# A hybrid attention, retention and expert layer: x loaded in column pieces and transposed raw, input projection in unequal blocks, experts in teams of four with 32 slots

**Profile.** The page is one execution under the profiler, slowest core; times in us unless marked ns, Lnnn a source line. Parts: engine busy times, 40 slices in busy tenths (PEclk is TensorE's granted clock), DMA queues, the critical chain, the costliest instruction groups (busy, mean ns, idle before and its releaser), DMA issues.

```text
span 1456.8 us, 17365 instructions
## 1 busy us (share of the span) xinstructions
PE 1381.3 (95%) x6665; PEld 777.1 (53%) x6665; DVE 494.2 (34%) x671; ACT 324.6 (22%) x513; POOL 61.0 (4%) x47
## 2 busy tenths in 40 slices
PE   4999999999998799999999999999999999999996
PEld 3888888888887443443434434334344343443432
DVE  5455977544754231131211311213113121131113
ACT  4445554555543010110101101011010010110100
POOL 1000035500100000000000000000000000000000
PEclk9999999999999899999999999999999999999999
DMA  7553544444655599999999999999999999999993
GB/s 271 191 176 132 186 160 142 158 162 148 231 173 214 213 405 422 421 423 422 421 422 422 422 422 422 422 422 422 422 422 422 423 422 422 421 423 422 422 422 161
DMA packets 94965, 482.51 MB, mean 331 GB/s; under 512 B 7609, under 2 KB 36289, under 8 KB 45265
## 3 DMA queue, kind: packets, MB, share of 16 engines
q1 hardware_dynamic: 94176, 478.84, 82.2%
q0 software_dynamic: 752, 3.18, 0.7%
HBM read 479.89 MB, written 2.10 MB: 331 GB/s over the span
## 4 chain that ended last, share of the span: by engine, by line
PE 80%; DMA 14%; DVE 3%; ACT 2%; issue 1%; SPq 0%; ACTq 0%; DVEq 0%; POOLq 0%
PE ps L1348 24%; DMA ring<-w_dram 13%; PE ps L1382 9%; PE ps L1110 9%; PE ps L1112 8%; PE ps L1111 8%; PE ps L1331 8%; PE ps L1311 8%; DVE w_lo L682 1%; ACT flat L630 1%; PE ps L1126 1%; DMA flat<-norm_g_dram 1%; ACT flat L618 1%; PE ps L1398 1%; DVE buf_a L665 0%
## 5 line engine op out<-in xcount | busy, mean ns | idle before, releaser
L1348 PE MATMUL ps<-ring,flat 128*64 128x512 f32 x2048 | 448.6, 593 | 23.0 <-DMA ring<-w_dram 22.0
L1348 PEld LDWEIGHTS ps<-ring,flat 128*64 128x64 f32 x2048 | 150.9, 137 | 315.5 <-issue 315.5
L1043 DVE TENSOR_TENSOR xs<-xs,ps 128x512 f32<-128x512 f32 x136 | 93.4, 687 | 486.9 <-PE ps L1331 465.0
L682 DVE TENSOR_TENSOR w_lo<-ring,w_hi 128x964 fp32r<-128x964 f32 (+2 forms) x144 | 180.7, 1276 | 148.1 <-ACT w_hi L428 147.5
L1110 PE MATMUL ps<-w_hi,zT_hi 128*128 128x482 f32 (+2 forms) x576 | 224.7, 390 | 5.3 <-DVE w_lo L682 5.3
L1382 PE MATMUL ps<-ring,flat 128*64 128x512 f32 x1024 | 224.0, 595 | 1.0 <-ACT flat L630 0.2
L1111 PE MATMUL ps<-w_lo,zT_hi 128*128 128x482 f32 (+2 forms) x576 | 222.1, 386 | 0.0
L1112 PE MATMUL ps<-w_hi,zT_lo 128*128 128x482 f32 (+2 forms) x576 | 222.0, 385 | 0.0
L428 ACT CAST w_hi<-ring 128x964 fp32r<-128x964 f32 (+2 forms) x144 | 142.8, 1015 | 116.4 <-PE ps L1112 116.2
L1382 PEld LDWEIGHTS ps<-ring,flat 128*64 128x64 f32 x1024 | 72.1, 137 | 142.8 <-issue 137.8
L626 ACT ACTIVATE flat<-ps 128x512 f32<-128x512 f32 x16 | 9.6, 597 | 558.8 <-PE ps L1348 558.8
(11 more groups left out here) (183 smaller groups left out, 518.5 us busy)
## 6 DMA issues: line engine op xcount, KB each, us to landing
ring<-w_dram SPq DMA_DIRECT2D x384, 1024.0 KB, 15.1
ring<-w_in_dram SPq DMA_DIRECT2D x52, 964.0 KB, 4.8
ring<-w_out_dram SPq DMA_DIRECT2D x16, 1024.0 KB, 5.0
ring<-w_in_dram SPq DMA_DIRECT2D x4, 940.0 KB, 4.8
xs<-x_dram SPq DMA_DIRECT2D x2, 1024.0 KB, 7.0
flat<-norm_g_dram POOLq DMA_DIRECT2D x2, 1024.0 KB, 8.2
out_dram<-xs SPq DMA_DIRECT2D x4, 512.0 KB, 2.6
const<-consts_dram POOLq DMA_DIRECT2D x1, 576.0 KB, 10.9
```

What stands on the lines that cost most here:

```text
L682: V.tensor_tensor(split(w_lo, u), raw(u), split(w_hi, u).bitcast(F32), ALU.subtract).then_inc(lo_done, 1)
L1043: V.tensor_tensor(xo, xo, ps[:, 3 - s % 2, :], ALU.add).then_inc(added, 1)
L1348: last = mm(ps[half, m // 2, :], h_e[:, c, half], w[m][:, cc * NB:(cc + 1) * NB], start=(c == 0), stop=(c == C - 1))
```

**Starting point.**

| what | value |
|---|---|
| median of 3 runs | 1459.16 us (1456.6 to 1461.06) |
| the profiled execution's own time | 1458.88 us |
| its span | 1456.8 us |
| TensorE busy | 1381.3 us (95%) |
| VectorE busy | 494.2 us (34%) |
| ScalarE busy | 324.6 us (22%) |
| DMA traffic | 482.51 MB, mean 331 GB/s |
| chain that ended last | PE 80%, DMA 14%, DVE 3%, ACT 2% |
| x load, two transfers of 1 MB | 7.0 us from issue to landing |
| gather of 128 slots (L1311) | 7.36 us a pair |

**Computes.**

```python
h = rms_norm(x, norm1_g)
proj = h @ w_in                                   # (256, 2048) @ (2048, 6736)
attn_out = dsa_attention(aq, ak, av, iq, ik, iw)  # index scores choose 64 keys a token, 8 heads
ret_out  = silu(rg) * rms_norm(retention(rotate(rq), rotate(rk), rv), ret_norm_g)
x = x + concatenate([attn_out, ret_out]) @ w_out  # (2048, 2048)
h2 = rms_norm(x, norm2_g)
# top group of four, then the top two of its eight experts; all experts' weights are read
a, b = h2 @ w1[e], h2 @ w3[e]                     # 32 x (2048, 512)
x = x + sum_e comb[:, e] * ((silu(a) * b) @ w2[e])  # 32 x (512, 2048)
```

**Change tried.** x is loaded in four column pieces and transposed without the gain; the gain is loaded as 16 rows, transposed into a column, and applied as a scale when the transposed x is split. The identity is loaded by itself, and the sum of squares and its root come after units 5 to 7. The input projection's blocks follow the boundaries of its parts: the index part in 512, 304 and 288 columns, the rest in eleven blocks of 512. The experts have 32 slots each and go in eight teams of four, each with 48 chunks.

```diff
-BLOCKS = 14
-BW = 2 * -(-IN_WIDTH // (2 * BLOCKS))
-SLOTS = 64
-PAIRS = EXPERTS // 2
+IN_BLOCKS = ([(IQ, NB), (IQ + NB, 304), (IQ + NB + 304, 288)] + [(AQ, NB), (AQ + NB, NB), (AK, NB)]
+             + [(RQ + i * NB, NB) for i in range(8)])
+SLOTS = 32
+TEAM = P // SLOTS
+TEAMS = EXPERTS // TEAM
+X_PARTS = 4
-PAIR_CHUNKS = 24
+UP_CHUNKS, DOWN_CHUNKS = 8 * TEAM, 4 * TEAM
+TEAM_CHUNKS = UP_CHUNKS + DOWN_CHUNKS
...
-        w_in_v = w_in.rearrange("l (p c) n -> (l p) c n", c=C)
+        w_in_v = w_in.rearrange("l (c p) n -> p (l c) n", p=P)
...
-            sp.dma_start(xs[:, 0, :], x_v[0]).then_inc(x_in[0], 16)
-            sp.dma_start(xs[:, 1, :], x_v[1]).then_inc(x_in[1], 16)
+            load_x(0)
+            sp.dma_start(ident, consts[:, IDENT:IDENT + P]).then_inc(ident_in, 16)
+            sp.dma_start(g_rows[:, :], norm1_g.rearrange("l (c p) -> (l c) p", p=P)).then_inc(g1_in, 16)
             for q in range(UNITS // 2):
+                if q == 1:
+                    for i in range(1, X_PARTS):
+                        load_x(i)
...
-            pool.dma_start(g_row, norm1_g.partition_broadcast(P)...).then_inc(g1_in, 16)
...
+            def round_z(k):
+                act.wait_ge(z_turned, k + 1)
+                for c in (2 * k, 2 * k + 1):
+                    nc.scalar.activation(zT_hi[:, c * 256:(c + 1) * 256], ps[:, k, c % 2 * 256:(c % 2 + 1) * 256],
+                                         ACT.Copy, scale=g_col[:, c:c + 1]).then_inc(zT_hi_done, 1)
...
             for u in range(UNITS):
+                if u < 8:
+                    round_z(u)
                 round_unit(u)
+                if u in (5, 6):
+                    for i in range(X_PARTS):
+                        act.wait_ge(x_in[i], 16)
+                    square_x(u - 5)
...
-            for th in range(TH):
-                v.wait_ge(x_in[th], 16)
-                gained(g_row, th, 0, P)
+            def rest_z(k):
+                v.wait_ge(zT_hi_done, 2 * k + 2)
+                for c in (2 * k, 2 * k + 1):
+                    V.scalar_tensor_tensor(zT_lo[:, c * 256:(c + 1) * 256], ps[:, k, c % 2 * 256:(c % 2 + 1) * 256],
+                                           g_col[:, c:c + 1], zT_hi[:, c * 256:(c + 1) * 256].bitcast(F32),
+                                           ALU.mult, ALU.subtract).then_inc(zT_lo_done, 1)
...
-            pe.wait_ge(z_done, TH)
-            turn_z()
+            for k in range(8):
+                turn_x(k)
...
-                    w = [landed_now(it, 4 * q + m) for m in range(4)]
-                    for cc in range(4):
-                        c = 4 * q + cc
-                        for m in range(4):
-                            half = slice(SLOTS * (m % 2), SLOTS * (m % 2 + 1))
-                            last = mm(ps[half, m // 2, :], h_e[:, c, half], w[m][:, cc * NB:(cc + 1) * NB],
-                                      start=(c == 0), stop=(c == C - 1))
-                    last.then_inc(ring_used, 4)
+                    for up in range(2):
+                        w = [landed_now(it, (2 * q + up) * TEAM + m) for m in range(TEAM)]
+                        for cc in range(4):
+                            c = 4 * q + cc
+                            for m in range(TEAM):
+                                part = slice(SLOTS * m, SLOTS * (m + 1))
+                                last = mm(ps[part, up, :], h_e[:, c, part], w[m][:, cc * NB:(cc + 1) * NB],
+                                          start=(c == 0), stop=(c == C - 1))
+                        last.then_inc(ring_used, TEAM)
...
-                    w = [landed_now(it, 16 + 2 * j + m) for m in range(2)]
+                    w = [landed_now(it, UP_CHUNKS + TEAM * j + m) for m in range(TEAM)]
                     for n in range(4):
-                        for m in range(2):
+                        for m in range(TEAM):
...
-                    last.then_inc(ring_used, 2)
+                    last.then_inc(ring_used, TEAM)
```

More of the change, by code:

```diff
@@ L52 @@
 NB = 512
-BLOCKS = 14
-BW = 2 * -(-IN_WIDTH // (2 * BLOCKS))
-SLOTS = 64
-PAIRS = EXPERTS // 2
+IN_BLOCKS = ([(IQ, NB), (IQ + NB, 304), (IQ + NB + 304, 288)] + [(AQ, NB), (AQ + NB, NB), (AK, NB)]
+             + [(RQ + i * NB, NB) for i in range(8)])
+BLOCKS = len(IN_BLOCKS)
+SLOTS = 32
+TEAM = P // SLOTS
+TEAMS = EXPERTS // TEAM
 PASSES = SEQ // SLOTS
 SENT, HIDDEN, OFF = -3.0e38, -1.0e38, -1.0e30
-ORDER = [3, 4, 5, 0, 1, 2] + list(range(6, BLOCKS))
 BLOCK_UNITS = 8
@@ L119, in build @@
         gr_col = sb("gr_col", [P, HEADS])
+        g_rows = sb("g_rows", [C, P])
+        g_col = sb("g_col", [P, C])
         ps = ctx.enter_context(nc.psum_tensor("ps", [P, 8, 512], F32))
@@ L198, in build @@
         landed = [sem(f"landed{i}") for i in range(RING)]
-        x_in = [sem("x_in0"), sem("x_in1")]
-        const_in, g1_in, gains_in = sem("const_in"), sem("g1_in"), sem("gains_in")
+        x_in = [sem(f"x_in{i}") for i in range(X_PARTS)]
+        ident_in, const_in, g1_in, gains_in = sem("ident_in"), sem("const_in"), sem("g1_in"), sem("gains_in")
+        g_turned, g_ready = sem("g_turned"), sem("g_ready")
         ret_gain_in, g2_in, router_in = sem("ret_gain_in"), sem("g2_in"), sem("router_in")
@@ L215, in build @@
         eps_set = sem("eps_set")
[L216 removed]
+        index_ready, rotated = sem("index_ready"), sem("rotated")
         bank_full, act_freed, dve_freed = sem("bank_full"), sem("act_freed"), sem("dve_freed")
@@ L269, in block_cols @@
         def block_cols(pos):
-            col = ORDER[pos] * BW
-            return col, min(BW, IN_WIDTH - col)
+            return IN_BLOCKS[pos]
         def unit(u):
@@ L318, in chunk, with team @@
             def chunk(k, number):
[L320 to L329, removed]
+                m = k % TEAM
+                if k < UP_CHUNKS:
+                    q, up = k // (2 * TEAM), k // TEAM % 2
+                    return (w3_v if up else w1_v)[bass.ds(number * TEAM + m, 1), q]
+                q = (k - UP_CHUNKS) // TEAM
+                return w2_v[bass.ds(number * TEAM + m, 1), :, q * 2048:(q + 1) * 2048]
+            def team(it, number):
+                for k in range(TEAM_CHUNKS):
+                    sp.wait_ge(ring_used, it * TEAM_CHUNKS + (k - RING + 1))
                     load(k, chunk(k, number))
@@ L344, in _ @@
                 load(k, chunk(k, 0))
-            for k in range(RING, PAIR_CHUNKS):
+            for k in range(RING, TEAM_CHUNKS):
                 sp.wait_ge(ring_used, k - RING + 1)
                 load(k, chunk(k, 0))
-            with sp.Fori(1, PAIRS) as it:
-                pair(it, it)
+            with sp.Fori(1, TEAMS) as it:
+                team(it, it)
             sp.wait_ge(flag_ready, 1)
@@ L353, in _ @@
                 with sp.Fori(1, PASSES) as pass_:
-                    with sp.Fori(0, PAIRS) as number:
-                        pair(pass_ * PAIRS + number, number)
-                store(8 * (PASSES * PAIRS + 1))
+                    with sp.Fori(0, TEAMS) as number:
+                        team(pass_ * TEAMS + number, number)
+                store(8 * (PASSES * TEAMS + 1))
             with sp.Else():
-                store(8 * (PAIRS + 1))
+                store(8 * (TEAMS + 1))
             sp.wait_ge(stored, 16 * 4)
@@ L413, in _, with square_x @@
             act.wait_ge(eps_set, 1)
-            for th in range(TH):
-                act.wait_ge(x_in[th], 16)
+            nc.scalar.activation(st[:, RSTD:RSTD + 1], st[:, EPS_AT:EPS_AT + 1], ACT.Sqrt).then_inc(warmed, 1)
+            act.wait_ge(g_turned, 1)
+            nc.scalar.copy(g_col[:, :], ps[:, 7, 0:C]).then_inc(g_ready, 1)
+            act.wait_ge(g_ready, 1)
+            def round_z(k):
[3 more added lines that the diff above has]
+                                         ACT.Copy, scale=g_col[:, c:c + 1]).then_inc(zT_hi_done, 1)
+            def square_x(th):
                 nc.scalar.activation(buf_b[:, th * D:(th + 1) * D], xs[:, th, :], ACT.Square,
                                      accum_out=st[:, SSQ + th:SSQ + th + 1]).then_inc(ssq_done, 1)
[L418 to L422, removed]
             def round_unit(u):
@@ L433, in evacuate @@
                 act.wait_ge(unit_used, BLOCK_UNITS * (pos + 1))
[L434 to L437, removed]
                 for th in range(TH):
@@ L506, in copy_zT @@
                     nc.scalar.copy(zT_part(nb, th), ps[:, 6 + th, :].rearrange("p (c t) -> p c t", c=4)).then_inc(zT_copied, 1)
-            act.wait_ge(rstd_ready, 1)
             for u in range(UNITS):
+                if u < 8:
+                    round_z(u)
                 round_unit(u)
+                if u in (5, 6):
+                    for i in range(X_PARTS):
+                        act.wait_ge(x_in[i], 16)
+                    square_x(u - 5)
+                if u == 7:
+                    act.wait_ge(ssq_done, TH)
+                    act.wait_ge(warmed, 1)
```

(119 more changed lines are left out.)

23 lines of the change are left out of this document (11 added, 12 removed).

**Outcome.** New time over old: 0.9769, so faster.

The changed kernel took 1425.05 us (median of 4 runs, 1424.78 to 1426.16) against 1459.13 us before (4 runs, 1456.6 to 1461.06): ratio 0.9769, 95% interval 0.9752 to 0.9786, 34.1 us less. The forecast was 1430 us in a range of 1420 to 1442.

A forecast was written before the change was run, and what follows sets the result against it. TensorE was taken to bound the projections after a late first matmul, and the DMA weight stream the expert stage. Start 15, blocks 0, early edge 5, end 12, clock 3 back: 1459 - 15 - 5 - 12 + 3 = 1430 us, range 1420 to 1442.

The forecast's parts named there:

- The start: Up to the first projection product: broadcast and multiply go, TensorE is the limit from there, about 15 us reach the end.
- the moment of that product: First projection product: last x piece lands near 10.5 us, two transposed pairs follow, product starts near 12.5 us, before 27.43.
- The blocks: Projection blocks: same number of matmuls and same columns, so a gain of 0.
- the stream is the floor: Expert stage: DMA queues bound it at 422 GB/s; 402.7 MB of weights need 954 us whatever TensorE does.
- the stream's restart and the early stalls: Start of expert stage: first ring slots come free some 3.5 us earlier and early stalls shrink, about 5 us.
- the end: Behind the weight stream, which stops near 1429 us: 28 us after it shrink to about 16, 12 us less.
- the 3 us for the clock: Tail: TensorE now idles between chunks, so its clock may fall and give 3 us back.
- four 32-column parts run side by side as two 64-column parts do: Expert products: four parts run side by side, so eight chunks take about 7 us instead of 13.91.
- more than 32 tokens: Expert stage, strongest way to slower (slower 0.04): an overfull expert brings seven more passes of 954 us, about 8,100 us.

**Why the prediction was right, and where it was not.**

The forecast was 29 us less, the kernel won 34.1, inside the range. Three parts carry it, each measured with that part alone put into the old kernel: the new start 11.9 us, the new blocks 7.5 us, the new experts 11.4 us, together 30.8 us. That the total came out within 5 us is in part luck: the gains at the start and at the end were taken 5.7 us too large in sum, while the projection stage, taken as nothing, gave 10.9 in the traces, 7.9 of them by the width of the products.

The main cause of the measured gain: three separate savings around a weight stream that hardly changed, an earlier first product (11.9 us), an earlier restart of the stream and a shorter end (11.4 us together), and products of a cheaper width (7.5 us).

**The start: right in mechanism, 3 us too large.** The forecast was that TensorE bounds what follows, so that an earlier first product reaches the end in full. It did: with the start alone changed, the first product came 12.5 us earlier and the kernel took 11.9 us less. The mis-sized term is the moment of that product: 12.5 us forecast, 15.7 measured. The last of the four pieces of x was to land at 10.5 us, with two transposed pairs (eight transposes) behind it. It was issued at 3.75 us and took the longest of the four to land:

```profile
DMA to landing us min/median/max: 3.9/9.2/10.7
```

So it landed near 14.4 us. The second, third and fourth piece are issued behind 1 MB of weights and share the DMA engines with it (their share is 1.01 to 1.05 from 11.3 us to 15.7): the second releases TensorE only at 11.32 us, and 24 of the 32 transposes, 4.4 us up to the first product, come after that.

**The blocks: the step that failed.** It said "same number of matmuls, same columns, so 0". The columns and the count are the same, but a product doesn't cost its columns plus a constant: one of 482 columns started 0.2205 us after the one before it, 19.7 ns over its columns at 2.4 GHz; one of 512 pays 13.9 ns, of 304 12.1, of 288 12.8. That is 295.7 us against 287.8 us for 1344 products, and with the blocks alone changed the kernel took 1451.54 us, 7.5 less. Equal blocks of 480 columns, with the order kept, took 1455.4 us, 3.7 less, with a distance of 0.2166 us; and the old kernel's own output projection, 512 columns wide, already has 0.2271 us. So the width does it, not the inequality or the order. What in the chip makes a product of 482 dearer stays open: a rule of rounding up to 16, tried with fourteen widths in one kernel, missed eight of them by 2 to 3.3 ns. At 480 columns, moving the second chunk's address left the mean distance (0.2166 and 0.2167 us); at 482 that was not tried.

The page "TensorE: Matmul & The Clock Gate" of the Trainium skill (Part 1, section "Wait — 56ns, not 53.3ns?") gives the warm distance of bf16 products as the columns at 2.4 GHz plus about 2.5 ns. The float32r products here, each with its own 128x128 weights, pay 12 to 20 ns, and not the same at every width, so for them the measurement decides.

**The experts: right that the stream is the floor.** The weights ran at 422 GB/s before and after, and the stream took 929.8 and 928.4 us, while TensorE's busy time fell from 1381 to 1049 us. (The forecast's 954 us are all 384 chunks of 1 MB at that rate; 12 of them had landed earlier, in the ring that was then full.) The edges moved. For the stream's restart and the early stalls 5 us were forecast, 3.5 and 1.5; the first ring slots came free 3.4 us earlier and the stream was 1.4 us shorter. The mis-sized term is the end: 28 us behind the last weights were to shrink to 16 plus 3 for the clock. The 19 are right (19.1, though as 17.4 and 1.7), but the old kernel had only 25.7: the forecast divided the bytes of the last window by the full rate and came to 1429 us, while the last chunk landed at 1431.1, as the rate fell to 115 and 16 GB/s in the stream's last two microseconds. So the end gave 6.6 us in place of 9. Of the 3 us for the clock 1.7 came: the last group of expert products took 5.37 us at the lower clock in place of 3.67. With the experts alone changed the kernel took 1447.63 us, 11.4 less, against the 14 of the forecast.

The forecast took from the old kernel that four 32-column parts run side by side as two 64-column parts do. Thirty-two records of expert products take 3.67 us in the new kernel at full clock, 64 took 13.91 in the old. The Trainium skill, page "TensorEngine Tiling (Array Packing)", section "Tiling Modes", lists 128x32 as four independent tiles and 128x64 as two; the trace agrees, 3.67 us against 6.96 (half of 13.91) for 32 records.

**The clock: not in the forecast for the projections.** The old kernel's trace has two stretches of 3.4 us at 1.2 GHz in the projections, worth about 3.4 us; the new one has none. The one stands behind a wait of TensorE of 2.9 us ahead of its first product, the other behind one of 1.79 us at 225 us. Such a wait isn't enough: with the experts alone changed, TensorE waited 1.80 us at the same place and stayed at 2.4 GHz, and with blocks of 480 columns it waited 3.04 us ahead of its first product and stayed at 2.4 GHz until 223.6 us.

These stretches are also not the 3.3 us by which the 34.1 exceed the three parts' sum of 30.8. The trace of each part alone has only one of the two, so its gain holds the other already. The difference lies behind the projections (table by windows, the stretch at 1.2 GHz behind the last projection product: the old kernel, the new one, then the start, the blocks and the experts alone):

```profile
467.50:488.00 20.50, 9.34 (x44) 9.06 (x44) 10.75 (x54) 5.01 (x11) 2.08 (x2) 0.50 0.86 360
445.10:465.60 20.50, 9.33 (x44) 9.06 (x44) 10.75 (x54) 5.09 (x11) 2.08 (x2) 0.50 0.85 356
452.90:476.80 23.90, 12.45 (x57) 12.18 (x58) 11.15 (x57) 5.99 (x12) 2.08 (x2) 0.50 0.78 325
457.40:481.30 23.90, 12.72 (x58) 12.44 (x59) 10.92 (x55) 5.73 (x12) 2.08 (x2) 0.50 0.77 321
464.60:488.50 23.90, 12.52 (x58) 11.88 (x57) 11.51 (x57) 5.99 (x12) 2.08 (x2) 0.50 0.80 334
```

From the last projection product to the first expert product, 31.3 us pass in the old and in the new kernel, and 32.8, 32.9 and 32.6 us in the three. So each part alone paid 1.3 to 1.6 us that the whole change doesn't pay, 4.5 us together; 0.8 us goes back because the new kernel's first product comes at 15.7 us and that of the start alone at 14.9. Why the stretch ends later in the three was not tried, and one trace of each kernel stands for it. Executions of one kernel differ in this too: thirteen of the old one took 1456.5 us where the granted clock was 0.991 on the mean, up to 1461.4 us where it was 0.987.

No expert had more than 32 tokens: the weights were read once (479 MB read in all).

**What to carry to other kernels.**

Where a DMA stream sets the length of a stage, work taken off TensorE pays only at the stream's two edges: find when the stream restarts and what follows its last byte, and size those. Read the cost of a matmul from the distance of the starts at each width that the kernel uses, before taking "same columns" as same time; here 482 against 512 columns was worth half a per cent of the kernel. When a load is cut into pieces to begin earlier, look for the moment at which each piece lands beside the other loads in flight, and for the work behind each: here the pieces landed at 4.7, 11.3, 13.1 and 14.4 us, and from the second on the transposes kept TensorE busy to the first product.

**What the runs showed of the hardware.**

A float32r product of 508 columns starts 0.2294 us after the one before it, one of 512 columns 0.2274 us: the wider is the cheaper one. In most units of the old kernel the distances repeat to the nanosecond or two (at 482 columns 213, 216, 223, 220, 222, 222, 222, 216, 220, 225, 230, 219 ns), while at 512 most are 226 or 227, and longer ones come nearly all within ten products of a break.

In the expert stage TensorE's granted clock was 0.82 on the mean with TensorE busy 63% of the time, and the four-part products still kept up with 422 GB/s of float32 weights. Only the last group, 5.37 us for 32 records in place of 3.67, sits on the path to the end: 1.7 us.
